# Expert loops: the copy of the transposed rows moved in VectorE's order, gathers moved in GpSimd's, and four result buffers in place of two

**Trace summary.** How to read it: one execution, slowest core, us unless ns; L and a number is a source line. 1 busy time by engine, 2 the same in 40 slices (tenths; PEclk the granted TensorE clock), 3 DMA queues, 4 the chain that set the end, 5 groups by cost and what they waited for, 6 DMA issues and landing times. The chain is left out here.

```text
span 5237.9 us, 68740 instructions; the slowest of 8 cores (5046.5 to 5237.9 us)
## 1 busy us (share of the span) xinstructions
PE 2908.2 (56%) x18292; PEld 1520.9 (29%) x18292; DVE 1958.7 (37%) x3655; ACT 1440.8 (28%) x2969; POOL 1503.5 (29%) x1530
## 2 busy tenths in 40 slices
PE   3677753346666666652255477784235676677600
PEld 1222321112333333320033344563122333333300
DVE  1123322643433333334631333221274533334458
ACT  1433312002222222220032465674211222223201
POOL 1111112005544545535610001000002333344365
PEclk7888875568888888885577688887567999999955
DMA  9888869988887878239996867876514888876398
GB/s 165 104 115 113 113 89 133 127 141 237 237 228 215 229 220 240 97 112 278 303 147 95 113 99 108 119 106 97 95 41 168 267 264 267 276 256 224 117 324 317
DMA packets 459057, 915.76 MB, mean 175 GB/s; under 512 B 200329, under 2 KB 276745, under 8 KB 442325
## 3 DMA queue, kind: packets, MB, share of 16 engines
q0 software_dynamic: 382816, 650.21, 62.2%
q1 hardware_dynamic: 75894, 261.14, 13.1%
HBM read 1459.30 MB, written 402.65 MB: 355 GB/s over the span
## 5 line engine op out<-in xcount | busy, mean ns | idle before, releaser
L1143 PE MATMUL ps<-m_ring,m_hgT 128*128 x3072 | 806.8, 410 | 126.6 <-ACT m_hgT L1189 111.3
L1221 DVE TENSOR_TENSOR m_yout<-ps,g2row 128x512 f32<-128x512 f32 x768 | 500.9, 687 | 564.9 <-PE ps L1163 474.1
L1163 PE MATMUL ps<-m_ring,m_hidT 128*128 x1536 | 429.6, 404 | 443.9 <-DVE m_hidT L1214 310.7
L1189 ACT ACTIVATE m_hgT<-ps 128x1024 bf16<-128x1024 bf16 x384 | 393.2, 1024 | 394.2 <-PE ps L1130 243.1
L1143 PEld LDWEIGHTS ps<-m_ring,m_hgT 128*128 128x128 bf16 x3072 | 316.2, 103 | 587.8 <-issue 374.0
L1197 ACT ACTIVATE m_sg<-ps 128x256 f32<-128x256 f32 x384 | 147.5, 384 | 1179.6 <-PE ps L1143 867.1
L1207 DVE TENSOR_TENSOR m_hid<-m_sg,ps 128x256 bf16<-128x256 f32 x384 | 161.7, 421 | 749.3 <-ACT m_sg L1197 494.8
L1336 DVE SCALAR_TENSOR_TENSOR x_tok<-m_ybt,kept,x_tok 128x1024 f32<-128x1024 f32 x256 | 329.0, 1285 | 219.0 <-DMA m_ybt<-y_scr,kept 194.6
L1078 POOL DMA_INDIRECT hb<-h_scr,kept x192 | 193.0, 1005 | 607.8 <-DVE m_hg L1236 544.3
L1290 POOL DMA_INDIRECT m_ybt<-y_scr,kept x256 | 314.1, 1227 | 178.8 <-issue 63.0
L1066 POOL DMA_INDIRECT m_ring<-w_scr,kept x192 | 189.8, 988 | 500.3 <-PE ps L1163 486.9
(11 more groups left out here) (268 smaller groups left out, 4427.4 us busy)
## 6 DMA issues: line engine op xcount, KB each, us to landing
y_scr<-m_yout SPq DMA_DIRECT2D x384, 512.0 KB
w_scr<-moe_w POOLq DMA_DIRECT2D x64, 1536.0 KB, 56.6
w_scr<-moe_w POOLq DMA_DIRECT2D x128, 512.0 KB, 43.9
wbuf<-ada_w POOLq DMA_DIRECT2D x24, 1024.0 KB, 11.7
g_w<-a_w_in POOLq DMA_DIRECT2D x32, 512.0 KB, 11.6
g_w<-a_w_out POOLq DMA_DIRECT2D x32, 512.0 KB, 6.2
x_scr<-x_tok SPq DMA_DIRECT2D x32, 512.0 KB, 8.4
x_tok<-x_scr SPq DMA_DIRECT2D x32, 512.0 KB
```

The lines of the kernel that those rows point to most:

```text
L1143: r = e.matmul(ps[2 + b % 2][:, :], lhsT=hgT[b % 2][:, kc, :], rhs=w, start=kc == 0, stop=kc == KC - 1)
L1163: r = e.matmul(ps[6 + dh][:, :], lhsT=hidT[b % 2][:, f * 128:(f + 1) * 128], rhs=w, start=f == 0, stop=f == 1)
L1189: e.activation(out=hgT[b % 2][:], in_=psb[b % 2].rearrange("p (k c) -> p k c", k=KC), func=AF.Copy).then_inc(act_t.h, act_t.tick((li, b)))
L1221: e.tensor_tensor(out=yout[b % 2][:, dh * 512:(dh + 1) * 512], in0=ps[6 + dh][:, :], in1=row(5, dh * 512, (dh + 1) * 512), op=ALU.mult).th ...
```

**Old kernel.**

- time, median of 3 runs: 5274.36 us (5253.45 to 5282.29)
- the profiled execution: 5239.85 us, span of its slowest core 5237.9 us
- spans of the 8 cores: 5046.5 to 5237.9 us
- granted TensorE clock of the slowest core: 0.791
- TensorE busy: 2908.2 us, 56%
- VectorE busy: 1958.7 us, 37%
- ScalarE busy: 1440.8 us, 28%
- GpSimd busy: 1503.5 us, 29%
- bytes moved by DMA: 915.76 MB, mean 175 GB/s

**Task.**

```python
def swiglu(x, wg, wu, wd):
    return (jax.nn.silu(x @ wg) * (x @ wu)) @ wd

def grouped_experts(xt, eidx, w, w_gate, w_up, w_down):
    ...
    x_pad = jnp.zeros((R, D), xt.dtype).at[dest].set(xt[tok_sorted])
    block_start = jnp.arange(n_blocks, dtype=jnp.int32) * M
    block_expert = jnp.minimum(jnp.sum(pad_ends[None, :] <= block_start[:, None], axis=1), E - 1)
    def run_block(args):
        xb, e = args
        return swiglu(xb, w_gate[e], w_up[e], w_down[e])
    y_pad = lax.map(run_block, (x_pad.reshape(n_blocks, M, D), block_expert)).reshape(R, D)
    y = y_pad[dest] * w_sorted[:, None].astype(xt.dtype)
    return jax.ops.segment_sum(y, tok_sorted, num_segments=T)
```

**Patch.** On VectorE the copy `turned(b - 1)` stands ahead of `hidden(b)`. On GpSimd five gathers instead of four precede the loop, and in the loop the gather of b + 5 waits for the transposes of b + 1 and is issued ahead of the wait for the down product of b and of the weights behind it; before, the gather of b + 4 was issued there, after the weights of the turn before. The result buffer and its semaphore become four.

```diff
@@
-            yout = [sb("yout_%d" % i, [128, D], F32) for i in range(2)]
+            yout = [sb("yout_%d" % i, [128, D], F32) for i in range(4)]
@@
+                    e.wait_ge(pe_t.h, pe_t.at((li, 0)))
+                    gather(4)
                     for b in range(NB):
-                        e.wait_ge(pe_t.h, pe_t.at((li, b)))
-                        if real(b + 4):
-                            gather(b + 4)
+                        if real(b + 5):
+                            e.wait_ge(pe_t.h, pe_t.at((li, b + 1)))
+                            gather(b + 5)
                         e.wait_ge(pe_y.h, pe_y.at((li, b, 1)))
                         if real(b + AHEAD):
                             weights(b + AHEAD)
@@
                         e.wait_ge(dve_y.h, dve_y.at((li, "y", b, 1)))
-                        e.dma_start(out=ybuf[b * 128:(b + 1) * 128, :], in_=yout[b % 2][:]).then_inc(y_out[b % 2].h, y_out[b % 2].dma((li, b)))
+                        e.dma_start(out=ybuf[b * 128:(b + 1) * 128, :], in_=yout[b % 4][:]).then_inc(y_out[b % 4].h, y_out[b % 4].dma((li, b)))
@@
                     def result(b):
-                        if b >= 2:
-                            e.wait_ge(y_out[b % 2].h, y_out[b % 2].at((li, b - 2)))
+                        if b >= 4:
+                            e.wait_ge(y_out[b % 4].h, y_out[b % 4].at((li, b - 4)))
@@
                     for b in range(NB + 1):
+                        if real(b - 1):
+                            turned(b - 1)
                         if real(b):
                             hidden(b)
                         if real(b - 1):
-                            turned(b - 1)
                             result(b - 1)
```

More of the change, by code:

```diff
@@ L133, in program @@
     hg_in = [sem("hg_in%d" % i) for i in range(4)]
-    y_out = [sem("y_out%d" % i) for i in range(2)]
+    y_out = [sem("y_out%d" % i) for i in range(4)]
     y_in = [sem("y_in%d" % i) for i in range(YS)]
@@ L1103, in _ @@
                         e.wait_ge(dve_y.h, dve_y.at((li, "y", b, 1)))
-                        e.dma_start(out=ybuf[b * 128:(b + 1) * 128, :], in_=yout[b % 2][:]).then_inc(y_out[b % 2].h, y_out[b % 2].dma((li, b)))
-                    for b in (NB - 2, NB - 1):
-                        e.wait_ge(y_out[b % 2].h, y_out[b % 2].at((li, b)))
+                        e.dma_start(out=ybuf[b * 128:(b + 1) * 128, :], in_=yout[b % 4][:]).then_inc(y_out[b % 4].h, y_out[b % 4].dma((li, b)))
+                    for b in range(NB - 4, NB):
+                        e.wait_ge(y_out[b % 4].h, y_out[b % 4].at((li, b)))
                 @block.tensor
@@ L1216, in result @@
                     def result(b):
-                        if b >= 2:
-                            e.wait_ge(y_out[b % 2].h, y_out[b % 2].at((li, b - 2)))
+                        if b >= 4:
+                            e.wait_ge(y_out[b % 4].h, y_out[b % 4].at((li, b - 4)))
                         for dh in range(2):
                             e.wait_ge(pe_y.h, pe_y.at((li, b, dh)))
-                            e.tensor_tensor(out=yout[b % 2][:, dh * 512:(dh + 1) * 512], in0=ps[6 + dh][:, :], in1=row(5, dh * 512, (dh + 1) * 512),
+                            e.tensor_tensor(out=yout[b % 4][:, dh * 512:(dh + 1) * 512], in0=ps[6 + dh][:, :], in1=row(5, dh * 512, (dh + 1) * 512),
                                             op=ALU.mult).then_inc(dve_y.h, dve_y.tick((li, "y", b, dh)))
```

**Effect.** The edit saved 3.3% of the run time.

| | before | after |
|---|---|---|
| time, median of 4 runs | 5278.32 us (5253.45 to 5288.48) | 5182.32 us (5099.46 to 5205.23) |
| ratio of undisturbed executions | | 0.9668, 95% interval 0.9591 to 0.9746 |
| profiled execution, its slowest core | 5239.85 us, core 1 | 5099.46 us, core 3 |
| first loop, median over the 8 cores | 1077 us | 978 us |
| second loop, median over the 8 cores | 927 us | 822 us |

In some executions the cores of one die run at a lower granted clock and take longer, three of the four timed ones after among them, so the median shows 96 us; the ratio, 0.0332 x 5278 = 175 us, compares undisturbed executions, of which the kernel times of the experiments are too.

A forecast was written before the change was run, and what follows sets the result against it. DMA was taken as the bound of the loaded loops, 4.8 and 4.1 us a block. Savings of 85 us in the first loop, 35 and 10 us in the second made 130 us: 5145 us, range 5040 to 5240.

The forecast's parts named there:

- Token rows late in the loaded stretches, and the gathers as the larger part: Expert loops under DMA load: ScalarE's copy, 1.44 us idle against 0.17, read as late rows; earlier gathers the larger effect.
- Why the gather helps: Both expert loops: a gather issued about one block earlier has about 5 us more lead and precedes one more weight load.
- Four result buffers "a few us": Expert loops: four result buffers take away short waits for stores, a few us, counted within the 130 us.
- The copy on VectorE, 0.4 us in quiet blocks and nothing under load: Quiet end of second loop: copy ahead of the next product lets gate-up start earlier, 4.0 us a block instead of 4.4.
- First loop: 85 us forecast: All 192 blocks of the first loop: 5.5 us a block in place of 5.94, 192 x 0.44 = 85 us.
- Second loop: 35 and 10 us forecast: Second loop: 158 loaded blocks at 4.8 us, 0.22 us less each, 35 us; 34 quiet blocks, 0.3 us each, 10 us.
- the bound of 4.1 us: Loaded second loop: DMA itself as the bound, 0.82 of 5.02 us a block, is 4.1 us.
- "Nothing outside the loops changes": Rest of the kernel, outside the two expert loops: no change in time expected.
- The way to a slower time, weights later in a full queue: Expert loops: earlier gathers and stores delay weights, TensorE waits, 0.1 us a block more, 5310 us; chance of slower 0.03.
- the likelier one, that the gathers give nothing and only the quiet blocks gain: Expert loops: DMA gives nothing and only the quiet blocks gain; called likelier than the slower time.

**Why the prediction was right, and where it was off.**

The main cause of the faster kernel is that the gathers of token rows, which came late, now stand ahead of one more weight load, together with result buffers enough to use that. Undoing the gather order alone in the changed kernel put the second loop back from 822 to 916 us (927 before), and the waits for rows in 600 us of it to 83.8 us on one core (61.0 before) and 70 us as the mean of the cores (53 before). Early gathers with four buffers, without the VectorE copy, took 852 us with the waits for rows at 6.2 us (mean 8), ratio 0.9807 (0.9734 to 0.9880) to the kernel before. With the copy moved as well rows are waited for again, 42.6 us on that core, because the loop then runs at a DMA share of 0.97 there: what is left is near the bound of the transfers. The measured ratio of the whole change is 0.9668 (0.9591 to 0.9746), 175 us; 130 us were forecast.

- **Token rows late in the loaded stretches, and the gathers as the larger part: right, from a row that does not show it.** With the gathers alone early, the kernel gained 94 us (ratio 0.9822, 0.9758 to 0.9886) and the wait for rows in the stretch fell from 61.0 to 3.2 us. But the prediction read late rows from one turn of core 1, in which ScalarE's copy of the transposed rows had been idle for 1.44 us (0.17 us in the quiet stretch). In that turn rows were not late: TensorE's transposes ran without a wait before them, from 4405.03 to 4405.64, and the copy started at 4407.00, 1.36 us after their recorded end.

```profile
4405.03 0.61 PE L1130 MATMUL ps<-ident_b,hb 128*128 128x128 bf16 x8
```

Rows were late in other turns (27 us of waits in 600 us on that core, 53 us as the mean), as here, where TensorE waits 2.51 us:

```profile
4303.70 0.61 PE L1130 MATMUL ps<-ident_b,hb 128*128 128x128 bf16 x8 [2.51 <-DMA hb<-h_scr,kept]
```

So the step from the row to late rows was wrong, and that the cause was there all the same was luck.
- **Why the gather helps: half right.** It named about 5 us more lead and the place ahead of one more weight load. With four buffers, VectorE's order of before and the same queue order, but the gather issued a turn later, the second loop took 861 us against 852 with both: the place does most of it, together with the 1.3 us by which a gather ahead of the weights leaves GpSimd sooner. The Trainium skill, page DMA: Bandwidth & Descriptors, section "Two DMAs through the same engine are not ordered", says that within one queue of an SDMA engine descriptors start in order; by that a gather behind a weight load starts after it, and this run agrees (waits for rows 21 us as the mean of the cores with the gather ahead, 53 us in the kernel before and 70 us with the gather order alone undone, with the gather behind).
- **Four result buffers "a few us": wrong, the step that failed.** Before, VectorE waited 17.3 us for stores in the stretch, which looks small. With early gathers and two buffers it waited 102.1 us, and with the copy moved as well 154.7 us; four buffers then bring the second loop from 884 to 822 us. The wait was covered by the wait for rows and came out when that went. The buffers without early gathers gave next to nothing (916 and 923 us). The Trainium skill, page DMA: Bandwidth & Descriptors, section "Issuing engines are not separate DMA queues", says that DMAs started by scalar, sync or gpsimd run on the same 16 engines and interleave. Whether the stores themselves became slower by GpSimd's loads was not measured.
- **The copy on VectorE, 0.4 us in quiet blocks and nothing under load: the mechanism right, the condition missed.** Alone it left the second loop at 923 us (927 before), ratio 0.9934 (0.9866 to 1.0002): part of the wait went over to rows (83 us on cores 0 to 3) and part, on the other cores, to ScalarE's copy. In the quiet end the turn fell from 4.38 to 3.89 us, 0.49 us for a forecast of 0.4 (0.3 in the sum). But once rows and stores no longer hold the turn, loaded blocks are like quiet ones: added to the two others, the copy took the second loop from 852 to 822 us, on two chips.
- **The terms of the sum.** First loop: 85 us forecast, 80 us measured on core 1 and 99 us as the median of the cores. Second loop: 35 and 10 us forecast, 110 us measured on core 1, 105 us as the median. The loaded blocks of the second loop were put at 4.8 us and ran at 4.4 to 4.5 us: the DMA share went from 0.82 to 0.96, farther toward the bound of 4.1 us than was thought. That term, 35 us for 158 blocks, comes to 158 x 0.58 = 92 us with the measured pace (5.02 to 4.44 us), and is the one that was mis-sized.
- **"Nothing outside the loops changes": 38 us more were measured there.** On core 1 the parts outside the two loops took 38 us longer in the one profiled execution of each kernel. Nothing in the change explains it, and it is why 190 us in the loops left 152 us of the span.
- **The way to a slower time, weights later in a full queue: did not come.** Weights are issued nine blocks ahead, and the kernel gained in every combination with the early gathers; TensorE's wait for weights in that stretch is at most 6.9 us on any core (5.6 before). Nor did the likelier one, that the gathers give nothing and only the quiet blocks gain: the gathers alone gave 94 us.

**What to carry to other kernels.**

Small transfers that the next step waits for belong ahead of bulk ones in the queue they share; here the place mattered more than the time of issue. A wait that looks small in the trace may be covered by another: ask which one comes out when the first is gone, and give it buffers in the same change (gathers alone 907 us, buffers without them next to nothing, both 852 us in the second loop). Single-part runs undersell parts that cover one another, so undo one part of the whole as well as adding one part alone. And idle time ahead of one instruction in one turn is no cause yet: look at what the named releaser did just before, and at the sum over the stretch.

**What the hardware showed that was not expected.**

The same loop on the same chip differs by die (cores 0 to 3 and 4 to 7). In the kernel before, the first loop took 1135 us on cores 0 to 3 and 1030 us on cores 4 to 7 (medians), and after the change 1063 and 928 us. On the second chip it was the other die: 1093 us on cores 4 to 7 and 976 us on cores 0 to 3, with the gathers alone. These are the busy times after the change, 600 us from 1300 us on, on cores 1 and 4:

```profile
1300.00:1900.00 600.00, 426.73 (x2354) 208.83 (x2352) 236.71 (x446) 149.97 (x215) 324.45 (x322) 0.88 0.87 244
```

```profile
1300.00:1900.00 600.00, 447.06 (x2629) 226.53 (x2676) 259.73 (x501) 171.78 (x244) 364.15 (x365) 0.93 1.00 274
```

Core 4 keeps its DMA engines busy at 1.00 and moves 274 GB/s, core 1 at 0.87 and 244 GB/s; the granted clock is 0.93 and 0.88. The second loop shows none of it: 814 to 836 us on all cores. The slower die sets the time of the kernel, and it gained less in the first loop (72 us for 102). Each core has its own tokens, but the slower half changed with the chip and not with the tokens. What slows it was not tried and stays open.

One thing goes with the slower die in all eight profiled executions. ScalarE's copy mostly starts 0.1 us after the recorded end of the transposes that release it, as here on core 4 before the change:

```profile
4303.68 0.61 PE L1130 MATMUL ps<-ident_b,hb 128*128 128x128 bf16 x8
...
4304.38 1.02 ACT L1189 ACTIVATE m_hgT<-ps 128x1024 bf16<-128x1024 bf16 x1 [0.17 <-PE ps L1130]
```

Among the copies that ScalarE was idle before, from 1300 to 1900 us, 18 to 53 of about 100 on each core of the slower die start more than 0.5 us late, and none on the faster die. After the change these delays add up to 92 to 115 us of the 600 us on each of cores 0 to 3. So on that die the hand-over from TensorE to ScalarE is often late. The turn with 1.44 us idle was one of these: before the change 82 of the 114 such copies of core 1 from 4000 to 4600 us were late too, though the second loop does not differ by die. Whether the late hand-overs slow the first loop, or both come from one cause, stays open.
